# A hybrid decoder layer: the first two weight granules land in quarters between chunks of x and are multiplied together

## The diff under test

The third kv granule moves ahead of the eight v granules. Granules 0 and 1 are loaded, rounded and split in quarters that alternate with chunks of x (two chunks of two k, then three of four), each quarter with a semaphore of its own, and a function twins() does quarter i of granule 0 and then quarter i of granule 1, into two banks. The third and fourth squares of x and their additions move into the loop behind the granules of steps 1 and 2, and the last two sums behind step 2. The reads of the first kv products stand at other steps.

```diff
@@ -55,7 +55,7 @@
     memx = [("memx", r, 0) for r in range(2)]
     v, q, u = granules("v", 2), granules("q", 2), granules("u", 2)
     merge, pa, mix = granules("merge", 8), granules("pa", 4), granules("mix", 4)
-    g = kv[:2] + v + kv[2:3] + q[:2] + kv[3:4] + q[2:4] + kv[4:5] + q[4:] + kv[5:6] + raw[:2] + kv[6:7] + u[:4]
+    g = kv[:3] + v + q[:2] + kv[3:4] + q[2:4] + kv[4:5] + q[4:] + kv[5:6] + raw[:2] + kv[6:7] + u[:4]
     g += kv[7:8] + raw[2:] + u[4:] + kv[8:9] + merge[16:22] + kv[9:10] + merge[22:27] + kv[10:11] + merge[27:] + kv[11:]
     g += merge[:8] + granules("pb", 4) + merge[8:12] + memx + merge[12:16] + pa + mem[:2]
     g += mix[:4] + mem[2:3] + mix[4:8] + mem[3:4] + mix[8:] + mem[4:6] + granules("mq", 1) + mem[6:] + granules("mo", 4)
@@ -71,6 +71,7 @@
 
 PARTS = {s: 4 if s in (0, 1, len(GRAN) - 1) else 1 for s in SPLIT_STEP}
 SPLIT_BEFORE = {s: sum(PARTS[r] for r in SPLIT_STEP[:i]) for s, i in SPLIT.items()}
+X_CHUNKS = ((0, 2), (2, 4), (4, 8), (8, 12), (12, 16))
 USED = {}
 for _s, _g in enumerate(GRAN):
     USED[_s] = USED.get(_s - 1, 0) + (_g[0] != "memx")
...
@@ -165,7 +166,7 @@
 TURN_AT = {s: t // 2 for s, t in tiles_at(7).items() if t % 2}
 OUT_AT = {s: t // 2 for s, t in tiles_at(8).items() if t % 2}
 assert max(OUT_AT) < STEP["pa", 0, 1]
-STAT_AT = KV0[2] - 6
+STAT_AT = 4
 GATE_AT = STEP["q", 1, 0]
 HID_AT = {STEP["raw", r, 0] + 1: r for r in range(4)}
 COMPRESS_AT = {STEP["raw", 1, 0] + 2: 0, STEP["raw", 3, 0] + 2: 1}
@@ -173,7 +174,7 @@
 LN_AT = LAST["v", 1] + 2
 KV_READ_AT = {}
 for _n in range(12):
-    KV_READ_AT.setdefault(max(KV0[_n] + 1, KV0[2] - 1 + _n), []).append(_n)
+    KV_READ_AT.setdefault({0: 9, 1: 11, 2: KV0[3] + 1}.get(_n, KV0[_n] + 1 + (_n == 3)), []).append(_n)
 V_TURN_AT = {KV0[4 + n] + 2: n for n in range(4)}
 MEM_STAT_AT = LAST["pa", 2]
 MEM_READ_AT = {}
@@ -363,7 +364,8 @@
             return bank[5 if (n, width) == (2, T) else 3 + n % 2][:, 0:width]
 
         landed = [sem(f"landed{i}") for i in range(RING)]
-        x_landed = [sem(f"x_landed{i}") for i in range(4)]
+        x_landed = [sem(f"x_landed{i}") for i in range(len(X_CHUNKS))]
+        twin_landed = [[sem(f"twin_landed{n}{i}") for i in range(4)] for n in range(2)]
         cols_landed, const_landed, wg_landed, late_landed, own_landed, out_stored = (sem(n) for n in ("cols_landed", "const_landed", "wg_landed", "late_landed", "own_landed", "out_stored"))
         hi_done, lo_done, used = sem("hi_done"), sem("lo_done"), sem("used")
         h_hi_done, h_lo_done = sem("h_hi_done"), sem("h_lo_done")
@@ -397,6 +399,10 @@
             size = 2048 // PARTS[s]
             return [slice(size * i, size * i + size) for i in range(PARTS[s])]
 
+        def part_no(s, i):
+
+            return 2 * i + s + 1 if s < 2 else SPLIT_BEFORE[s] + i + 1
+
         def tile_of(t):
 
             pair, hp, e = t // 4, (t // 2) % 2, t % 2
@@ -430,10 +436,22 @@
                     sp.dma_start(raw[SLOT[s]][:], stream[name][j, k]).then_inc(landed[SLOT[s]], 16)
 
                 sp.dma_start(cols[:], cols_d).then_inc(cols_landed, 16)
-                granule(0)
-                for i in range(4):
-                    sp.dma_start(x_all[:, 4 * i:4 * i + 4], xt[:, 4 * i:4 * i + 4]).then_inc(x_landed[i], 16)
-                for s in range(1, len(GRAN)):
+                def twin(s, i):
+                    sp.dma_start(raw[SLOT[s]][:, 512 * i:512 * i + 512], stream["kv"][s, 0, :, 512 * i:512 * i + 512]).then_inc(twin_landed[s][i], 16)
+
+                def x_chunk(i):
+                    a, b = X_CHUNKS[i]
+                    sp.dma_start(x_all[:, a:b], xt[:, a:b]).then_inc(x_landed[i], 16)
+
+                twin(0, 0)
+                x_chunk(0)
+                twin(1, 0)
+                x_chunk(1)
+                for i in range(1, 4):
+                    twin(0, i)
+                    twin(1, i)
+                    x_chunk(i + 1)
+                for s in range(2, len(GRAN)):
                     granule(s)
                 sp.wait_ge(y_done, 1)
                 sp.dma_start(out, y[:]).then_inc(out_stored, 16)
@@ -469,8 +487,8 @@
                 def split_ready(s, quarter):
 
                     if quarter < PARTS[s]:
-                        pe.wait_ge(hi_done, SPLIT_BEFORE[s] + quarter + 1)
-                        pe.wait_ge(lo_done, SPLIT_BEFORE[s] + quarter + 1)
+                        pe.wait_ge(hi_done, part_no(s, quarter))
+                        pe.wait_ge(lo_done, part_no(s, quarter))
 
                 def weights(s):
                     split_ready(s, 0)
@@ -503,14 +521,28 @@
                         mm = pe.matmul(acc(("v", j)), a, w_lo[:, 512 * i:512 * i + 512], start=False, stop=k == DK - 1)
                     mm.then_inc(used, 1)
 
-                def turning(s, n, b_hi, b_lo, width, parts_ready):
+                def twins():
+
+                    for i in range(4):
+                        for s in range(2):
+                            split_ready(s, i)
+                            w_hi, w_lo = hi[s], lo[SLOT[s]]
+                            dst = turn_bank(s, T)
+                            for k in range(4 * i, 4 * i + 4):
+                                if s == 0:
+                                    pe.wait_ge(h_lo_done, k + 1)
+                                a, b = w_hi[:, P * k:P * k + P], w_lo[:, P * k:P * k + P]
+                                pe.matmul(dst, a, h_hi[:, k], start=k == 0, stop=False)
+                                pe.matmul(dst, a, h_lo[:, k], start=False, stop=False)
+                                mm = pe.matmul(dst, b, h_hi[:, k], start=False, stop=k == DK - 1)
+                            if i == 3:
+                                mm.then_inc(used, 1)
+
+                def turning(s, n, b_hi, b_lo, width):
 
                     w_hi, w_lo = weights(s)
                     dst = turn_bank(n, width)
                     for k in range(DK):
-                        parts_ready(k)
-                        if k >= 4 and k % 4 == 0:
-                            split_ready(s, k // 4)
                         a, b = w_hi[:, P * k:P * k + P], w_lo[:, P * k:P * k + P]
                         pe.matmul(dst, a, b_hi[:, k], start=k == 0, stop=False)
                         pe.matmul(dst, a, b_lo[:, k], start=False, stop=False)
@@ -552,17 +584,19 @@
                     mm.then_inc(mv_turned, 1)
 
                 for s, (name, j, k4) in enumerate(GRAN):
-                    if name == "kv":
+                    if s == 0:
+                        twins()
+                    elif name == "kv" and j >= 2:
                         if j >= 3:
                             pe.wait_ge(kv_read, j - 1)
-                        turning(s, j, h_hi, h_lo, T, lambda k: pe.wait_ge(h_lo_done, k + 1) if j == 0 else None)
+                        turning(s, j, h_hi, h_lo, T)
                     elif name == "mem":
                         if j >= 2:
                             pe.wait_ge(mem_read, j - 1)
                         if j == 0:
                             pe.wait_ge(m_lo_done, 2)
                             pe.wait_ge(scores_read, TILES)
-                        turning(s, j, m_hi, m_lo, MEM, lambda k: None)
+                        turning(s, j, m_hi, m_lo, MEM)
                     elif name == "v":
                         gating_values(s, j, k4)
                     elif name == "raw":
@@ -579,7 +613,7 @@
                             mm = pe.matmul(bank[6 + j % 2][:, 128:128 + P], raw[SLOT[s]][:, P * k:P * k + P], blocks[:, k].rearrange("p g n -> p (g n)"),
                                            start=k == 0, stop=k == 15)
                         mm.then_inc(used, 1)
-                    elif name != "memx":
+                    elif name not in ("kv", "memx"):
                         moving(s, name, j, k4)
 
 
@@ -751,20 +785,30 @@
                     act.wait_ge(mv_turned, n + 1)
                     act.activation(mv[:, :, MD * n:MD * n + MD], bank[7 if n == 3 else 5][:, 0:MEM].rearrange("p (c d) -> p c d", c=2), ACT.Copy).then_inc(mv_kept, 1)
 
-                round_granule(0)
+                def round_twin(s, i):
+                    act.wait_ge(twin_landed[s][i], 16)
+                    part = slice(512 * i, 512 * i + 512)
+                    act.activation(hi[s][:, part], raw[SLOT[s]][:, part], ACT.Copy).then_inc(hi_done, 1)
+
+                def round_x(i):
+                    act.wait_ge(x_landed[i], 16)
+                    for k in range(*X_CHUNKS[i]):
+                        act.activation(h_hi[:, k], x_all[:, k], ACT.Copy, scale=col("g_mix", k)).then_inc(h_hi_done, 1)
+
+                round_twin(0, 0)
                 act.wait_ge(cols_landed, 16)
-                for k in range(DK):
-                    if k % 4 == 0:
-                        act.wait_ge(x_landed[k // 4], 16)
-                    act.activation(h_hi[:, k], x_all[:, k], ACT.Copy, scale=col("g_mix", k)).then_inc(h_hi_done, 1)
-                round_granule(1)
```

(49 more changed lines are left out.)

## The computation

```python
def rmsnorm(x, g):
    xf = x.astype(jnp.float32)
    y = xf * lax.rsqrt(jnp.mean(xf * xf, axis=-1, keepdims=True) + NORM_EPS)
    return (y * g.astype(jnp.float32)).astype(x.dtype)

        h = rmsnorm(x, norm_mix_g[l])
        proj = h @ w_in[l]
        q, kv, nsa_g, u, v, merge_g = jnp.split(proj, split_points, axis=-1)
...
        o_a = nsa_attention(q, kc, vc, kv[:, :, 2], kv[:, :, 3], kv[:, :, 4], kv[:, :, 5], nsa_gates)
        o_b = spatial_gating(jax.nn.gelu(u), jax.nn.gelu(v), sgu_ln_g[l], sgu_ln_b[l], sgu_ws[l], sgu_b[l])
        g = jax.nn.sigmoid(merge_g).reshape(b, s, N_BRANCHES, D_MODEL)
        merged = g[:, :, 0] * (o_a @ w_proj_a[l]) + g[:, :, 1] * (o_b @ w_proj_b[l])
        x = x + merged @ w_mix_out[l]
        ...
        x = x + mo @ w_mo[l]
        hf = rmsnorm(x, norm_ffn_g[l])
        gt, up = jnp.split(hf @ w_ffn_in[l], 2, axis=-1)
        x = x + (jax.nn.silu(gt) * up) @ w_ffn_out[l]
    return rmsnorm(x, norm_final_g)
```

## The kernel as it stood

| | before |
|---|---|
| median of the runs | 898.86 us (898.01 to 899.71) |
| the profiled execution | 898.89 us |
| its span, slowest core | 896.9 us (cores 889.6 to 896.9) |
| TensorE matmul busy | 773.1 us (86%) |
| VectorE busy | 688.8 us (77%) |
| ScalarE busy | 583.3 us (65%) |
| moved by DMA | 273.96 MB, mean 305 GB/s |
| chain that ended last | TensorE 49%, DMA 29%, VectorE 12%, ScalarE 6% |

### Profiler output for the unedited kernel

The page is one execution under the profiler, slowest core; times in us unless marked ns, Lnnn a source line. Parts: engine busy times, 40 slices in busy tenths (PEclk is TensorE's granted clock), DMA queues, the critical chain, the costliest instruction groups (busy, mean ns, idle before and its releaser), DMA issues.

```text
span 896.9 us, 9895 instructions; the slowest of 8 cores (889.6 to 896.9 us)
## 1 busy us (share of the span) xinstructions
PE 773.1 (86%) x3884; PEld 620.4 (69%) x3884; DVE 688.8 (77%) x547; ACT 583.3 (65%) x483; POOL 63.8 (7%) x57
## 2 busy tenths in 40 slices
PE   4899999999999998799998999977776777677775
PEld 3788888887887787598898777755554555454554
DVE  5899734368668886999976999978777777777775
ACT  5873334346568767867755898866766676566663
POOL 0133004000000077000000000000000000000000
PEclk9999999999999999899999999999999999999998
DMA  9997655988979996999999999999999999999991
GB/s 284 335 308 237 217 177 186 301 269 276 329 251 310 345 336 228 273 342 342 344 339 345 330 340 343 342 331 347 345 337 329 345 348 341 336 344 343 343 329 69
DMA packets 38782, 273.96 MB, mean 305 GB/s; under 512 B 4432, under 2 KB 4944, under 8 KB 5712
## 3 DMA queue, kind: packets, MB, share of 16 engines
q1 hardware_dynamic: 37440, 271.14, 90.0%
q10 hardware_dynamic: 1296, 2.18, 0.8%
HBM read 272.78 MB, written 0.52 MB: 305 GB/s over the span
## 4 chain that ended last, share of the span: by engine, by line
PE 49%; DMA 29%; DVE 12%; ACT 6%; issue 2%; SPq 0%; ACTq 0%
DMA raw<-w_out 12%; PE banks L491 10%; DVE lo L924 9%; PE banks L492 9%; DMA raw<-w_up 7%; DMA raw<-w_gt 7%; PE banks L515 6%; PE banks L517 6%; PE banks L516 6%; ACT hi L738 4%; PE banks L528 3%; DMA raw<-w_kv 2%; PE banks L679 2%; PE banks L579 2%; PE banks L658 1%
## 5 line engine op out<-in xcount | busy, mean ns | idle before, releaser
L924 DVE TENSOR_TENSOR lo<-raw,hi 128x2048 fp32r<-128x2048 f32 (+1 forms) x257 | 567.3, 2232 | 126.8 <-ACT hi L738 125.8
L738 ACT ACTIVATE hi<-raw 128x2048 fp32r<-128x2048 f32 (+1 forms) x257 | 470.4, 1851 | 198.9 <-PE banks L517 75.8
L491 PE MATMUL banks<-hi,st_b 128*128 128x512 f32 x416 | 169.6, 408 | 48.6 <-DVE lo L924 36.5
L492 PE MATMUL banks<-lo,st_b 128*128 128x512 f32 x416 | 163.1, 392 | 0.0
L491 PEld LDWEIGHTS banks<-hi,st_b 128*128 128x128 f32 x416 | 78.1, 188 | 84.7 <-issue 64.4
L491 PE MATMUL banks<-hi,ff_st 128*128 128x512 f32 x176 | 73.2, 416 | 37.5 <-DVE lo L924 20.3
L491 PE MATMUL banks<-hi,st_a 128*128 128x512 f32 x208 | 85.7, 412 | 6.6 <-DVE lo L924 5.9
L492 PEld LDWEIGHTS banks<-lo,st_b 128*128 128x128 f32 x416 | 78.2, 188 | 13.9
L515 PE MATMUL banks<-h_hi,hi 128*128 128x512 f32 x192 | 76.4, 398 | 13.2 <-DVE h_lo L928 13.2
L492 PE MATMUL banks<-lo,st_a 128*128 128x512 f32 x208 | 83.5, 401 | 0.0
L516 PE MATMUL banks<-h_lo,hi 128*128 128x512 f32 x192 | 75.8, 395 | 0.0
(11 more groups left out here) (195 smaller groups left out, 828.6 us busy)
## 6 DMA issues: line engine op xcount, KB each, us to landing
raw<-w_gt SPq DMA_DIRECT2D x44, 1024.0 KB, 32.2
raw<-w_up SPq DMA_DIRECT2D x44, 1024.0 KB, 32.8
raw<-w_out SPq DMA_DIRECT2D x44, 1024.0 KB, 33.8
raw<-w_merge SPq DMA_DIRECT2D x32, 1024.0 KB, 10.3
raw<-w_mix SPq DMA_DIRECT2D x16, 1024.0 KB, 15.1
raw<-w_kv SPq DMA_DIRECT2D x12, 1024.0 KB, 7.6
raw<-w_v SPq DMA_DIRECT2D x8, 1024.0 KB, 23.9
raw<-w_q SPq DMA_DIRECT2D x8, 1024.0 KB, 8.0
```

The lines of the kernel that those rows point to most:

```text
L491: pe.matmul(acc((name, j)), st, w_hi[:, 512 * i:512 * i + 512], start=k == 0, stop=False)
L492: mm = pe.matmul(acc((name, j)), st, w_lo[:, 512 * i:512 * i + 512], start=False, stop=k == kn - 1)
L738: act.activation(hi[i % HI_SLOTS][:, part], raw[SLOT[s]][:, part], ACT.Copy).then_inc(hi_done, 1)
L924: dve.tensor_tensor(lo[SLOT[s]][:, part], raw[SLOT[s]][:, part], hi[i % HI_SLOTS][:, part].bitcast(F32), ALU.subtract).then_inc(lo_done, 1)
```

## A guess before measuring

The prediction took TensorE as the limit through the head: 168 matmuls done at 55.5 us instead of 59.8 us, a gain of 4.3 us carried to the end. Off the kernel before, that was written as 894.8 us, range 889.5 to 899.5.

## On the chip

The edit cost 1.1% of the run time.

The changed kernel is slower. Its median is 909.59 us beside 898.74 us of the kernel before; the ratio is 1.0113, with a 95% interval of 1.0098 to 1.0127, or about 10 us. By the 2% bound it is "within 2%". On record were 894.8 us and a range of 889.5 to 899.5 us: the time lies outside it, on the slow side.

The account below looks back on a forecast made before the run.

Parts of the forecast that it names:

- That TensorE is the limit of the head, and that its lead in matmuls is carried on: Head of the kernel: TensorE busy 10.00 us between 60 and 70 us; its lead in matmuls lasts to the end.
- The time at which x has landed: Head: at 328 GB/s the 6.3 MB of x and granules 0 and 1 are there at about 22.7 us.
- The wait of TensorE ahead of the third kv granule: After granule 1, about 29.5 us: TensorE waits for squares, rounding and rest until about 34.3 us.
- The 422 ns: After the wait ahead of granule 2: mean of matmuls at the slow pace; granule 2 ends at 46.8 us.
- The time of the sums: After two v granules: sums ready at 54.6 us, TensorE waits 2 us, 168 matmuls done at 55.5 us, before 59.8.
- GpSimd's two copies of the sum: At the sums: two copies of 2.27 us, part of the chain that makes TensorE wait 2 us.
- The order of reads later costs little: After the sums: the changed order of reads takes little from the 4.3 us gain; no size given.
- The counter-case: Strongest way to no gain: both new waits lower the granted clock, statistics chain ends 4 us later; 900 us, no chance given.
- The sum itself: Whole kernel: the gain of 4.3 us taken from the time of the kernel before, written as 894.8 us.

## Afterwards

### Why the prediction was wrong

The prediction had 894.8 us, with a range of 889.5 to 899.5 us, for a gain of 4.3 us; the kernel took 909.59 us, 10 us more than before. The main cause is that TensorE comes to wait for VectorE, and this in two ways. First, the loads of the first two granules in quarters bring x late, and VectorE gets its work late. Its busy time in the first 40 us fell from 24.9 to 17.3 us on one core (some 1.5 us of it only moved), and the kernel with only the new head was 1.0079 of the kernel before (1.0063 to 1.0094). With the same two granules loaded whole the changed kernel was 1.0071 in place of 1.0113. Second, in the new order the third kv granule no longer covers VectorE afterwards. From the first matmul of the sums of squares to the fourth kv granule VectorE has a chain of 29.2 us on one core, while TensorE has 88 matmuls, 20 us; the kernel with only the new order was 1.0082 of the kernel before (1.0060 to 1.0104). Taking 3.1 us of VectorE's work out of that chain shortened the stretch by 3.1 us and brought the changed kernel from 1.0090 (1.0059 to 1.0121) to 1.0036 (1.0020 to 1.0052) on one chip; the same cut left the kernel before where it was (1.0006). The later place of the sums of squares is not a cause: with them back in the head the ratio was 1.0123 beside 1.0113.

Point by point:

- **That TensorE is the limit of the head, and that its lead in matmuls is carried on** is the step that failed and turned the sign: the prediction counted the matmuls done when the sums of squares have been used, and took a lead there for a gain at the end. The row it rests on showed TensorE busy for 10.00 us of 10 and VectorE for 9.91. With both engines that full the order alone, with the work of both unchanged, cost 0.8%: a kv granule is 48 matmuls, 11 us of TensorE, for one rest of 2.3 us; a v granule 12 matmuls, 2.7 us; a q granule 8 matmuls, 1.8 us, for the same rest. In the kernel before, the third kv granule stood between the v and the q granules and let VectorE do the first two reads of kv products (3.5 us each) beside its matmuls. Moved ahead of the v granules it was spent where VectorE could use it less: with the order alone VectorE was busy only 13.88 of the 20 us from 40 to 60 us (16.81 us in the kernel before). Its idle time there ended with ScalarE's roundings (2.02, 0.43 and 3.63 us), which run three granules ahead and no more, and stand behind the roots. No run gave the roundings more room, so this last step is argued from the waits and not shown.
- **The time at which x has landed.** Forecast was 22.7 us for the 6.3 MB, at 328 GB/s from a row of whole loads. On one core the roundings of the last chunk could start only at 30.92 us, and by 24.51 us when the same 6 MB came as whole granules. So most of the error is the loads in pieces: the rate from 10 to 20 us was 264 GB/s with quarters and 327 without. The rate of one pattern of loads had been carried over to another.
- **The wait of TensorE ahead of the third kv granule.** Forecast were 4.8 us of wait, from 29.5 to 34.3 us, and a stretch at the slow pace behind it. On one core the first matmul of that granule came at 41.36 us, 3.1 us after the last of the pair, and soon behind it some of 0.43 us (0.23 us before and later). The mechanism was right and the wait even shorter than forecast; it ended 7 us late, with x. The 422 ns that the prediction read as the slow pace are something else: a matmul is recorded with 0.39 us at the full pace, where the starts are 0.23 us apart, and with 0.63 us at the slow pace, where they are 0.43 us apart, and 422 ns is the mean of such records. That it is close to 0.43 us is luck.
- **The time of the sums.** Forecast were 168 matmuls done at 55.5 us, a lead of 4.3 us. The matmul of the sums started at 59.58 us on one core, where the kernel before would have had 168 at 52.79 + 36 x 0.23 = 61.1 us: a lead of 1.5 us was left. On six of the eight cores TensorE then waited 0.8 to 2.4 us for GpSimd's two copies of the sum, a wait that the prediction had (2 us): over the six cores with a clock of 0.98 or more the last matmul of the sums came at 60.6 us in the median, where the kernel before would have been there at 51.9 + 8.3 = 60.2 us. So in the median there was no lead left at all. The next 30 us lost 8 us more on every core: 28.4 us for the 88 matmuls, 20 us of TensorE, from the last matmul of the sums to the fourth kv granule.
- **"The order of reads later costs little"** was not looked into. The read of the second kv product must be over before the fourth kv granule can use its bank, and with both reads, the inversion and six rests in the chain TensorE waited 0.6, 3.2 and 2.2 us there on one core; the matmuls of the q granule between the last two waits and some of the next granule came at 0.43 us. Together 6.0 us of waits and some 3 us of slow pace: they eat the lead of 1.5 us and leave 7.5 us, where the matmuls of the gates, up to which both kernels do the same work, were 8.3 us late on this core.
- **The counter-case** named a lower clock through the new waits and a sum 4 us late, 900 us. The sum was 4 us late on one core (59.58 in place of 55.5 us), but between 40 and 60 us the clock was not lower there than in the kernel before (0.91 and 0.83), and the loss of 8 us behind the sum was not in it. The direction was right, its mechanism was not the one that counted.
- **The sum itself** has a small slip: 898.86 us less 4.3 us is 894.6 us, not 894.8.

The quarters did what they are for in one place: the first matmul came at 10.36 us instead of 13.74 us on one core. The Trainium skill, page "Perfetto Trace Analysis", section "DMA Optimizations", has both sides: smaller pieces may let some transfers start sooner, and may end the whole sooner where the DMA engines are generally idle, while larger pieces use the bandwidth better, for instance 4 or 8 KB in place of 2 KB. The trace agrees with both: the DMA share was 0.96 from 10 to 20 us, so there was hardly idle time to use, and the stretch with rows of 2 KB per partition (a quarter) among larger ones went at 264 GB/s where rows of 8 KB went at 320.

### What to carry to other kernels

When two engines are both nearly always busy in a stretch (here 10.00 and 9.91 of 10 us), count for each kind of granule how much it asks of either engine: a long granule of one engine among short ones is cover for the other, and moving it away can make the first engine wait even if the work of both is unchanged. Follow the second engine's chain from one fixed event to the next and lay the first engine's work beside it, before a lead at one point is taken for a gain at the end. And a landing time is not bytes over a rate read elsewhere: smaller pieces between others had a rate of their own here, 264 in place of 320 GB/s.

### What the runs showed of the hardware

- An inversion (reciprocal) of 128x512 float32 on VectorE took 3.35 us, where an addition of two such tiles took 0.69 us and one of 128x2048 took 2.29 us. Cut to 16 columns it took 0.24 us.
- Loads of 256 KB as 128 rows of 2 KB, mixed with loads of 0.5 and 1 MB, moved 264 GB/s from 10 to 20 us on one core at a DMA share of 0.96; whole loads of 1 MB moved 320 to 327 GB/s at 0.98 to 1.00.
- After a TensorE wait of 3.2 us the matmuls of the next q granule started 0.43 us apart instead of 0.23 us, and the granted clock from 80 to 100 us was 0.83 against 1.00 before; two waits of 3.2 and 2.2 us were thus dearer than their 5.4 us, by some 3 us (15 matmuls at the slower pace, an estimate).
